# FoX prompt attention: the mask products of a block issued behind the values of the preceding block

## The edit

The mask products of a block leave `scores` and become a function of their own, `masked_scores`. In the loop over blocks it is called behind the values of the preceding block and ahead of the transposes; at the start and between two pairs it still follows its scores directly. The order of the semaphore steps of TensorE (`FP_PE`) is changed to match: the mark `S` (scores are complete) comes behind `V` (values are done). The PSUM bank is written out, as `bank` is no longer at hand.

```diff
--- before.py
+++ after.py
@@ -492,7 +492,7 @@
                          + [x for i in QB for x in if_ahead(u, "e", i)[:1] + of_pair(u, piece_names(i, 0)[:1]) + if_ahead(u, "e", i)[1:] + of_pair(u, piece_names(i, 0)[1:])]
                          + (more(u + 1, "e", 0) if u < 3 else []) + [f"{u}R"]], first=1)
         FP_PE = Steps("0S0", "0S1",
-                      *[y for u in PAIRS_Q for y in [f"{u}ko"] + [x for i in QB for x in of_pair(u, ([f"S{ahead(i)}"] if ahead(i) else []) + ([f"V{i - 1}"] if i else []) + piece_names(i, None))]
+                      *[y for u in PAIRS_Q for y in [f"{u}ko"] + [x for i in QB for x in of_pair(u, ([f"V{i - 1}"] if i else []) + ([f"S{ahead(i)}"] if ahead(i) else []) + piece_names(i, None))]
                         + ([f"{u + 1}S0", f"{u + 1}S1"] if u < 3 else []) + [f"{u}rt", f"{u}V{NTT - 1}", f"{u}R"]])
 
         FS_DVE = Steps("qz", *[f"q{p}{k}" for p in range(4) for k in range(2)], "lfs", "lfn", "ncs")
@@ -1478,8 +1478,11 @@
                         for hh in range(2):
                             r = slice(HD * hh, HD * hh + HD)
                             mm(ps[:, bank(hh, a), 0:e - a], fqk[r, u, P * i:P * i + P], fqk[r, 4 + u, a:e], True, e < w)
+
+                def masked_scores(u, i):
+
                     for hh in range(2):
-                        last = mm(ps[:, bank(hh, w - P), P * (i % 4):P * (i % 4) + P], identb[:, :], fmaskb[:, :], False, True)
+                        last = mm(ps[:, 2 * hh + (i % 2 if i < 4 else (P * i) // 512), P * (i % 4):P * (i % 4) + P], identb[:, :], fmaskb[:, :], False, True)
                     FP_PE.mark(last, fp_pe, f"{u}S{i}")
 
                 def probs(u, i):
@@ -1519,8 +1522,9 @@
                             last = mm(ps[r, 6 + i // 4, P * (i % 4):P * (i % 4) + P], vp[u][:, k, r], ptt[:, hh, k, :], k == 0, k == i)
                     FP_PE.mark(last, fp_pe, f"{u}V{i}")
 
-                scores(0, 0)
-                scores(0, 1)
+                for i in range(2):
+                    scores(0, i)
+                    masked_scores(0, i)
                 for u in PAIRS_Q:
                     if u:
                         pe.wait_ge(*fa(f"{u - 1}R"))
@@ -1532,10 +1536,13 @@
                             scores(u, ahead(i))
                         if i:
                             values(u, i - 1)
+                        if ahead(i):
+                            masked_scores(u, ahead(i))
                         probs(u, i)
                     if u < 3:
-                        scores(u + 1, 0)
-                        scores(u + 1, 1)
+                        for i in range(2):
+                            scores(u + 1, i)
+                            masked_scores(u + 1, i)
                     pe.wait_ge(*fd(f"{u}r"))
                     pe.wait_ge(*fa(f"{u}{piece_names(NTT - 1, 0)[-1]}"))
                     for k in range(NTT):
```

## The computation

```python
def fox_prompt(q, k, v, logf):
    B, T, H, D = q.shape
    c = jnp.cumsum(logf, axis=1)
    ...
    def block(args):
        i, q_i, c_i = args
        s = jnp.einsum('bqhd,bkhd->bhqk', q_i, k, preferred_element_type=F32) * scale
        s = s + (c_i[..., :, None] - c_keys[..., None, :])
        qpos = i * Q_BLOCK + jnp.arange(Q_BLOCK)
        s = jnp.where(key_pos[None, :] <= qpos[:, None], s, -jnp.inf)
        p = jax.nn.softmax(s, axis=-1)
        return jnp.einsum('bhqk,bkhd->bqhd', p.astype(v.dtype), v)
```

## The kernel as it stood

| what | value |
|---|---|
| median of the runs before | 4204.73 us |
| profiled execution, its own time | 4192.24 us |
| its span | 4190.7 us |
| PE busy over the span | 3923.3 us (94%) |
| DVE busy | 1362.8 us (33%) |
| ACT busy | 640.1 us (15%) |
| stretch 785 to 985 us (FoX of the first layer): PE / DVE / ACT busy | 152.99 / 85.35 / 85.47 us |
| granted clock in that stretch | 0.91 |
| granted clock from 900 to 935 us, within it | 1.00 |

### Its profile

How to read it: one execution, slowest core, us unless ns; L and a number is a source line. 1 busy time by engine, 2 the same in 40 slices (tenths; PEclk the granted TensorE clock), 3 DMA queues, 4 the chain that set the end, 5 groups by cost and what they waited for, 6 DMA issues and landing times.

```text
span 4190.7 us, 57285 instructions
## 1 busy us (share of the span) xinstructions
PE 3923.3 (94%) x21558; PEld 2919.2 (70%) x21558; DVE 1362.8 (33%) x2909; ACT 640.1 (15%) x1277; POOL 317.5 (8%) x547
## 2 busy tenths in 40 slices
PE   8899999978989999999998999997889899999998
PEld 5687687745558888866656876875546688887665
DVE  3355224344143333300043542243431433332001
ACT  2222101343000000000022320123420000000000
POOL 1000001411100000000011000023020000000000
PEclk9999999998989999999999999999989899999998
DMA  5300211134411111211123002122181111112121
GB/s 132 26 1 1 57 31 48 44 118 172 162 51 41 40 40 48 62 57 42 36 76 16 1 12 57 31 59 80 61 293 62 41 40 43 47 40 82 39 62 42
DMA packets 277997, 250.58 MB, mean 60 GB/s; under 512 B 24636, under 2 KB 237696, under 8 KB 276496
## 3 DMA queue, kind: packets, MB, share of 16 engines
q1 hardware_dynamic: 244400, 144.89, 13.8%
q0 software_dynamic: 33376, 102.70, 7.3%
HBM read 214.70 MB, written 32.83 MB: 59 GB/s over the span
## 4 chain that ended last, share of the span: by engine, by line
PE 82%; DVE 7%; issue 5%; POOLq 2%; POOL 1%; ACT 1%; DMA 1%; DVEq 0%; another core or an unknown queue 0%; ACTq 0%
PE ps L882 78%; PE ps L886 4%; POOL big L782 1%; POOLq L781 1%; POOLq L782 1%; DVE hT L2373 1%; DVE hT L1726 0%; ACT wd L2739 0%; DMA out_fox_k_prompt<-big 0%; DVE xT L1924 0%; DVE big L1967 0%; DVE big L1962 0%; DVE big L1969 0%; DVE big L1971 0%; DVE wd L1964 0%
## 5 line engine op out<-in xcount | busy, mean ns | idle before, releaser
L882 PE MATMUL ps<-hT,ring 128*128 128x352 f32 (+1 forms) x3712 | 1059.1, 436 | 12.6 <-DVE hT L2373 6.1
L882 PEld LDWEIGHTS ps<-hT,ring 128*128 128x128 f32 x3712 | 703.8, 192 | 312.6 <-issue 18.4
L882 PE MATMUL ps<-big,wd 128*128 128x352 f32 (+3 forms) x2576 | 702.0, 432 | 14.8 <-DVE big L1969 7.2
L882 PEld LDWEIGHTS ps<-big,wd 128*128 128x128 f32 (+2 forms) x2576 | 457.6, 190 | 255.4 <-issue 16.1
L882 PE MATMUL ps<-xT,ring 128*128 128x264 f32 x1408 | 345.4, 389 | 11.7 <-DVE xT L2401 11.7
L882 PEld LDWEIGHTS ps<-xT,ring 128*128 128x128 f32 x1408 | 269.9, 192 | 58.7 <-DVE xT L2401 12.6
L882 PE MATMUL ps<-hT,wd 128*128 128x264 f32 (+1 forms) x1184 | 274.8, 410 | 0.0
L882 PEld LDWEIGHTS ps<-ring,hT 128*128 128x128 f32 (+1 forms) x2304 | 239.7, 183 | 13.8 <-issue 12.7
L882 PE MATMUL ps<-ring,hT 128*128 128x128 f32 (+1 forms) x2304 | 242.0, 275 | 2.6 <-ACT xT L2618 2.6
L882 PEld LDWEIGHTS ps<-hT,wd 128*128 128x128 f32 (+1 forms) x1184 | 204.7, 183 | 38.3 <-DVE hT L2309 2.8
L2442 DVE TENSOR_TENSOR xT<-ps,xT 128x1056 f32<-128x1056 f32 x16 | 20.1, 1258 | 598.6 <-PE ps L882 598.6
(11 more groups left out here) (390 smaller groups left out, 3674.5 us busy)
## 6 DMA issues: line engine op xcount, KB each, us to landing
ring<-in_w_in SPq DMA_DIRECT2D x60, 512.0 KB, 3.8
ring<-in_w_gate SPq DMA_DIRECT2D x44, 512.0 KB, 4.6
ring<-in_w_up SPq DMA_DIRECT2D x44, 512.0 KB, 4.0
wd<-in_w_down SPq DMA_DIRECT2D x16, 1408.0 KB, 7.1
x_kept<-xT POOLq DMA_DIRECT2D x32, 528.0 KB, 3.9
xT<-x_kept POOLq DMA_DIRECT2D x32, 528.0 KB, 9.9
big<-in_cache_fox_k SPq DMA_DIRECT2D x48, 256.0 KB, 4.8
big<-in_cache_fox_k POOLq DMA_DIRECT2D x48, 256.0 KB, 6.0
```

Of the source, the lines that this page charges most:

```text
L882: return pe.matmul(out, lhsT, rhs, start=start, stop=stop, skip_group_check=True)
```

## On the chip

Run time went up by 1.1%.

| | before | after |
|---|---|---|
| median of the runs | 4200.67 us | 4244.98 us |
| profiled execution's span | 4190.7 us | 4241.8 us |
| PE busy | 3923.3 us (94%) | 3949.2 us (93%) |

The ratio is 1.011, 95% interval 1.0098 to 1.0122; it leaves out one slow run of the kernel before, of 5398.4 us. The kernel got slower by 44 us from median to median, inside the range that was given and 7 us above the predicted time. The median of before is that of four runs; the 4204.73 us that stood ahead of the prediction was that of the first three.

The account below looks back on a forecast made before the run. The prediction took a ring of TensorE, VectorE and ScalarE as the bound: some 4.7 us a pair, 37 us in eight pairs, taken as 33 us since one pair's loss may vanish, giving 4238 us, range 4212 to 4268 us.

Parts of the forecast that it names:

- The ring: FoX prompt attention: TensorE's way round over VectorE and ScalarE lengthens by the values put ahead of the masks, some 4.7 us a pair.
- The rounds i = 3, 4, 5: Loop steps over blocks in a head pair, said to lengthen by 0.8, 1.0 and 1.31 us for the values put first.
- The round i = 6: Loop step over blocks after i = 5, said to lengthen by 1.53 us, the time of 24 passes of values.
- the small round, i = 1: Early loop step with only 4 passes of values, said to lengthen by at most 0.2 us.
- The clock: A TensorE that waits longer could be granted a lower clock: high side only, up to 4280 us.
- The part that vanishes: First layer: one pair's loss may vanish behind TensorE's 14.3 us wait for a key output buffer that ScalarE gets late.
- The way to the other side: Hidden slack in the exponential's chain, or reordered transposes and copies filling TensorE's wait: time stays at 4203 us; no separate chance given.

## Review

### Why the time rose by 1.1%

The main cause is that VectorE's reduction of a block's scores is released behind the values of the preceding block instead of ahead of them. In the round whose values take 1.31 us, the reduction's chain (1.09 us on VectorE, 1.04 us for the exponential and 0.56 us for a copy on ScalarE) could start only behind those values, and TensorE's wait at its end grew from 0.93 to 2.32 us. This costs 5.3 us a pair of heads: in one pair the rounds concerned took 31.67 us instead of 26.36 at a granted clock of 0.98, and with TensorE kept at full clock by unread products in the waits another pair took 45.46 us instead of 40.16. Over the eight pairs that makes 42 us, if every pair pays the same. A lower clock of TensorE adds about 33 us, and two waits that were there before swallow about 25.

Point by point:

- **The ring, foreseen at 4.7 us a pair, measured 5.3.** The step was that the way round from TensorE over VectorE and ScalarE and back gets longer by the time of the values put ahead of the masks. It was right and its terms nearly so. The rounds i = 3, 4, 5 were put at 0.8, 1.0 and 1.31 us and lost 0.80, 1.04 and 1.24 us. The round i = 6 was put at 1.53 us more and lost 1.50 (8.62 us from its scores to the next values, where it had taken 7.12). What was mis-sized is the small round, i = 1, put at 0.2 us at most: the rounds i = 1 and 2 together lost 0.73 us (5.59 instead of 4.86), as TensorE's wait for the copies of the transposes also grew (1.00 to 1.68 us ahead of the values of block 1).
- **The clock had no term in the sum; it is a second cause and nearly as large as the first.** The prediction named it only as a way to the high side, up to 4280 us. With waits of 2.2 to 2.5 us in three rounds, TensorE worked for 4.60 and 5.24 us of two stretches of 8 us, and then the granted clock was 0.52 for 6 us (1.2 of 2.4 GHz), where 28 passes took 3.26 us instead of 1.75. The third and fourth pairs therefore grew by 8.9 to 10.0 us, not by 5.3. Filling the waits with unread products made the changed kernel 20.3 us faster on the same chip (1.0133 to 1.0078 of the kernel before), so the lower clock has a cost of its own. The Trainium skill, in "TensorE: Matmul & The Clock Gate", section "A second HAM failure mode: psum-queue depth-cycling", tells of a bf16 kernel in which short and frequent idle times between groups of matmuls make the clock swing between its two levels; this trace agrees for an f32 kernel, with the 0.52 above, between stretches at 1.00.
- **The part that vanishes was put at one pair's loss in the first layer, some 4 us; it is about 12 us in each layer.** In the second pair TensorE waits for a buffer of the keys, which is freed by a store that GpSimd issues behind a queue of loads, and not by the pace of the pair: the store was issued at 844.38 us before and at 845.09 us after, although the first pair ended 11 us later. The wait shrank from 14.3 to 2.4 us in the first layer and from 14.8 to 2.1 us in the second. With the change in the first pair of each layer alone the kernel took 0.9992 of the kernel before (0.9982 to 1.0001); with the change in the third pair of each layer alone it took 18.3 us more, 9.2 us for each of the two pairs.
- **The sum.** In the two profiles, with the shrinking of the two waits counted back, the pairs grew by 10.1, 7.4, 9.0 and 10.0 us in the first layer and by 10.1, 10.1, 8.9 and 9.6 us in the second, 75 us in all. The ring is 8 x 5.3 = 42 us of them, if it costs every pair what was measured in the third and fourth; the 33 us left are put down to the clock, as a remainder. Less 24.6 us of hidden loss (11.83 and 12.73) this makes 51 us, the difference of the spans (4241.8 less 4190.7). The prediction had 37 less 4 us, on a time before of 4205 us. The medians lie 44 us apart, and the prediction came within 7 us of the measured time by luck: it left out two terms, the clock's 33 us and some 20 us more of hidden loss, that largely cancel.
- **The way to the other side**, slack in the chain or a fill by reordering that would have left the time as it was, did not come: the chain followed at once. Two more bf16 products at the new place, with the masks where they were, cost nothing (1.0001, 0.9991 to 1.001), so it is not the neighbours of the masks that matter, but who waits for them.

How large the clock's part is in the first two pairs of a layer was not isolated, and the clock's part differs from run to run: the changed kernel took 1.011 of the kernel before in one set of runs and 1.0133 in another, and its fourth pair 47.9 to 50.2 us.

### What to carry to other kernels

Before an instruction is moved behind others in its engine's queue, look who waits for it: a product of 0.28 us whose result releases two other engines is worth the whole time of what is put ahead of it. Where TensorE then waits in each round, price the clock too: compare the granted clock of the stretch before and after, and the passes where it falls to its lower level (here 28 of them took 3.26 us instead of 1.75). Before a loss per stage is multiplied by the number of stages, look for a wait in the next stage that ends on something independent of it, and take that off.

### What the runs showed of the hardware

Adding work made the kernel faster. Some 40 unread f32 products a pair, issued where TensorE would have waited, raised the granted clock of the fourth pair from 0.91 and 0.93 to 1.00 and shortened it from 50.20 and 47.88 us to 45.46 and 45.47. Ten of them (20 passes) took 2.40 us, 0.12 us a pass, where the values' passes with their 64 columns of weights take 0.065 us (1.31 us for 20). The width of the weights is not the only difference: the values alternate between two heads, whose results go to different halves of PSUM's partitions, and no run here tells the two apart.
